# A hybrid encoder step on one core: the gated y normalised inside the SSD scan, B and C projected before xs, branch b begun in the last scan step

### What does this kernel compute?

```python
u = h @ w_in      # columns [pool_in | z | xBC | dt | gate_a | gate_b]
xbc_c = silu(causal_conv(xBC))                 # xs (2048), B (4 x 128), C (4 x 128)
y, h_last = ssd_scan(xs, dt, A, Bm, Cm, h0)    # chunks in order, a state handed on
y = (y + d_skip * xs) * silu(z)
yg = y.reshape(L, 4, 512)                      # 4 groups
yg = yg * rsqrt(mean(yg * yg, axis=-1) + EPS)  # the grouped RMSNorm
y = yg * norm_w
merged = sigmoid(g_a) * (a_out @ w_branch_a) + sigmoid(g_b) * (y @ w_branch_b)
x = x + gate1 * (merged @ w_out)               # then a SwiGLU and a final RMSNorm
```

### What does the change do?

- **Order of the xBC tiles.** B and C (tiles 16 to 23) are projected first, xs after them. The first scan step's chunks need B, C and the first four xs tiles, so SP waits for 6 stores of each of two buffers instead of 12, and loads chunk 0 while the other xs tiles are projected. PE does `ssd_tokens` of chunk 0 before the last xBC unit; DVE does `chunk_operands` and ACT the decays of chunk 0 before the last conv tile. The conv buffers `raw` and `cv` move to the place of the adaLN buffers, and their zeroing from POOL to DVE.
- **Thirds.** The first two thirds of the projection go ahead of the first step; each step's thirds are those of the next step, and the last step has none.
- **Norm in the scan.** After the gate, ACT squares the chunk, DVE reduces over the four tiles, PE sums over partitions by one product with ones (one step later, behind the turn), DVE and POOL make the rms, PE spreads it (end of the step; the bank 5 products of the next step wait for the chunk normed before), DVE multiplies the gated chunk, and only then SP stores it. `group_sum`, `spread_rms`, `group_variance`, `y_norm` and `tokens_rms` go. `norm_w` moves into the making of the high and low part (`y_high`, `y_low`).
- **Branch b.** y of group 0 is loaded back in the last scan group and split beside steps 33 and 34. The first piece of branch b stands in the last step in place of its thirds. The low parts of group 1 are made after the last piece of group 0.
- **In the step itself.** On DVE the order of joining y and carrying the state changes, PE's bank 7 product goes first, and the sample's start state is turned one step sooner. Loads of the pooled tiles and some weights change places in SP's queue.

```diff
@@ PE, end of xBC and the step @@
+            full_unit("xbc", 38, 66, 0, act_a)
             ssd_tokens(0, 0, 0)
+            full_unit("xbc", 39, 69, 1, act_a)
+            third_of(0, 0)
+            third_of(0, 1)
...
+            def ssd_square_sum(t, b=5):
+                pe.wait_ge(sum_ready, t + 2)
+                pe.matmul(PS[:, b, 2 * P:2 * P + 1], y_sum[:, :], ones[:, 0:1], start=True, stop=True).then_inc(ssd_n, 1)
+            def ssd_spread(t):
+                pe.wait_ge(rms_ready, t + 2)
+                pe.matmul(PS[:, 5, 0:CH], y_var[:, 1:2].broadcast_to([P, P]), ident[:, :], start=True, stop=True)\
+                  .then_inc(ssd_r, 1)
...
             ssd_products(g, j, k, c)
             if ahead:
                 ssd_tokens(*ahead)
-            third_of(b, 2 * k)
+                third_of(b, 2 * k + 2)
+            else:
+                branch_b(0, 0, 0)
...
             ssd_turn(g, j, k)
+            ssd_square_sum(t - 1)
...
-            third_of(b, 2 * k + 1)
+            if ahead:
+                third_of(b, 2 * k + 3)
+                ssd_spread(t - 1)
@@ DVE, the step, after joining y and the state @@
             if ahead:
                 chunk_operands(*ahead)
+            else:
+                branch_b_start()
+                branch_b_sums(0, 0, 0)
...
+            chunk_gate(t, g * 3 + j, k)
+            chunk_variance(t - 1)
...
+            chunk_square_sum(t)
+            if ahead:
+                chunk_norm(t - 1, (k + 2) % 3)
@@ DVE, last scan group and branch b @@
+                    if k:
+                        lo((g * 3 + j) * 2 + U_SSD + 1 + k, k - 1)
+                    if last and k < 2:
+                        y_low(0, 2 * k)
+                        y_low(0, 2 * k + 1)
...
+                if g == 0:
+                    for f in range(4):
+                        y_low(1, f)
@@ ACT, the step @@
+                    chunk_squares(b * 3 + k, k)
+                    if not (last and k == 2):
+                        copy_third(b, 2 * k + 3)
+                    if last and k < 2:
+                        for f in range(2):
+                            y_high(0, 2 * k + f)
@@ POOL @@
+            def chunk_rms(t):
+                pool.wait_ge(var_ready, t + 2)
+                pool.tensor_tensor(y_var[:, 1:2], y_var[:, 0:1], half[:, 0:1], ALU.pow).then_inc(rms_ready, 1)
...
+                chunk_rms(t - 1)
+                if t + 2 < GROUPS * NCH:
+                    causal(t + 2)
```

More of the change, by code:

```diff
@@ L1099, in _ @@
             e.then_inc(dt_cum, 1)
-            with pe.Fori(0, 12) as i:
-                for v in range(2):
-                    u = i * 2 + v
-                    full_unit("xbc", u + 16, u * 3, v, act_a)
             def ssd_tokens(g, j, k):
@@ L1503, in conv_tile @@
                         dve.tensor_scalar(cv[v][:, 0:T + 3], raw[v][:, 0:T + 3], tap,
-                                          cols_conv[:, ds(n_ + 4 * CT, 1)], ALU.mult, ALU.add).then_inc(cv_step, 1)
+                                          cols_conv[:, ds(tile + 4 * CT, 1)], ALU.mult, ALU.add).then_inc(cv_step, 1)
+            dve.sem_inc(yg_ready, 3)
             lo(17, 1)
-            with dve.Fori(0, 11) as i:
+            with dve.Fori(0, 4) as i:
                 for v in range(2):
-                    conv_tile(i * 2 + v, v, i)
-            conv_tile(22, 0, 11)
-            conv_tile(23, 1, 11, ahead=False)
+                    conv_tile(i * 2 + v, v, i, i * 2 + v + 16)
+            with dve.Fori(4, 11) as i:
+                for v in range(2):
+                    conv_tile(i * 2 + v, v, i, i * 2 + v - 8)
+            conv_tile(22, 0, 11, 14)
             def tokens_of(ap):
@@ L1567, in ssd_step, with three_chunks @@
                         dve.memset(state[:, :, :], 0.0).then_inc(state_ready, 1)
+                chunk_square_sum(t)
+                if ahead:
+                    chunk_norm(t - 1, (k + 2) % 3)
+            def three_chunks(g, j, first_c, ahead, last=False):
+                for k in range(3):
+                    ssd_step(g, j, k, first_c + k if first_c else 0, (g, j, k + 1) if k < 2 else ahead)
+                    if k:
[3 more added lines that the diff above has]
+                        y_low(0, 2 * k + 1)
@@ L1666, in means @@
                 assert count[0] == PL_DONE[j]
+            branch_b_sums(0, 0, 1)
+            chunk_norm(GROUPS * NCH - 2, 1)
+            chunk_variance(GROUPS * NCH - 1, 4)
+            branch_b_sums(0, 1, 0)
+            chunk_norm(GROUPS * NCH - 1, 2)
+            lo(U_B + 2, 0)
+            branch_b_sums(0, 1, 1)
+            for q in range(2):
+                dve.wait_ge(gp_store[q], 12 * 16)
+            tails_copied()
             dve.memset(pool_x[:, 0:PW], 0.0).then_inc(pl_set, 1)
             dve.wait_ge(pl_set, 1)
+            dve.wait_ge(y_last, 16)
@@ new lines, in _, with pooled_part, pooled_parts @@
+            for k in range(3):
+                dve.wait_ge(y_store[k], (12 - k // 2) * 16)
+            for q in range(2):
+                dve.wait_ge(edge_store[q], 16 * GROUPS)
+            def pooled_part(gi, m):
+                dve.wait_ge(pm_h, 2 * gi + m + 1)
+                hi_, lo_ = pooled[gi % 2]
+                dve.tensor_tensor(lo_[:, m, :], pooled_in[gi][:, m, :], hi_[:, m, :].bitcast(F32), ALU.subtract)\
+                   .then_inc(pm_l, 1)
+            def pooled_parts(gi):
+                for m in range(2):
+                    pooled_part(gi, m)
@@ new lines, in _ @@
+                        if piece == (1 if g else 4):
+                            means(2 * g)
+                        if piece == (3 if g else 6):
+                            window_sums(2 * g + 1)
+                        if piece == (4 if g else 7):
+                            means(2 * g + 1)
+                        if 0 < g < GROUPS - 1 and piece >= 4:
+                            y_low(g + 1, piece - 4)
+                        if g == GROUPS - 1 and piece >= 6:
+                            pooled_part(0, piece - 6)
@@ L1706, in a_lows @@
+                if g == 0:
+                    for f in range(4):
+                        y_low(1, f)
+            dve.sem_inc(mm_free["pool"], 3)
             def a_lows(gi):
@@ L1715, in _ @@
             lo(U_POOL + 1, 1)
-            pooled_parts(0)
             for gi in range(GROUPS):
```

592 lines of the change are left out of this document (297 added, 295 removed).

### What does the profiler show before the change?

The page is one execution under the profiler, slowest core; times in us unless marked ns, Lnnn a source line. Parts: engine busy times, 40 slices in busy tenths (PEclk is TensorE's granted clock), DMA queues, the critical chain, the costliest instruction groups (busy, mean ns, idle before and its releaser), DMA issues.

```text
span 2492.5 us, 36698 instructions
## 1 busy us (share of the span) xinstructions
PE 2334.4 (94%) x13811; PEld 2252.1 (90%) x13811; DVE 1269.8 (51%) x2056; ACT 623.7 (25%) x1007; POOL 104.9 (4%) x151
## 2 busy tenths in 40 slices
PE   5699999998899999998999897989999999999995
PEld 5599999998799999988999896879999999999995
DVE  6665544555566767635557545543334434333345
ACT  1423223432333232322121423221111111111111
POOL 0000000000111111101000000010000000000000
PEclk9699999999899999988999998999999999999997
DMA  6265523332555465642223333211111111111104
GB/s 192 71 192 161 169 65 89 89 97 83 176 180 178 157 191 179 199 133 86 87 87 120 108 132 127 85 55 48 42 42 42 42 50 42 42 42 44 48 25 152
DMA packets 319867, 258.75 MB, mean 104 GB/s; under 512 B 13443, under 2 KB 293701, under 8 KB 319807
## 3 DMA queue, kind: packets, MB, share of 16 engines
q1 hardware_dynamic: 263535, 204.11, 27.1%
q10 hardware_dynamic: 52368, 41.57, 5.3%
q0 software_dynamic: 3904, 12.26, 1.4%
HBM read 195.69 MB, written 62.21 MB: 103 GB/s over the span
## 4 chain that ended last, share of the span: by engine, by line
PE 50%; issue 43%; DVE 4%; ACT 1%; DMA 1%; POOL 1%; SPq 0%; ACTq 0%; DVEq 0%; POOLq 0%
PE PS L988 28%; PE PS L1144 11%; PE PS L1126 2%; PE PS L1194 2%; PE PS L1120 1%; PE PS L1123 1%; DVE ada_sum L1382 1%; DVE hf L1400 1%; PE PS L1110 1%; PE PS L1133 1%; PE PS L1029 1%; PE PS L1067 1%; DMA ada_first<-in_w_ada 0%; PE PS L1205 0%; DVE pool_s L1653 0%
## 5 line engine op out<-in xcount | busy, mean ns | idle before, releaser
L988 PE MATMUL PS<-act_a_hi,w_hi 128*128 128x364 f32 (+1 forms) x1344 | 448.4, 334 | 25.2 <-DVE act_a_lo L1613 15.1
L1340 DVE TENSOR_TENSOR w_lo<-w_raw,w_hi 128x1024 fp32r<-128x1024 f32 x156 | 195.5, 1253 | 493.8 <-ACT w_hi L641 492.1
L988 PE MATMUL PS<-act_a_lo,w_hi 128*128 128x364 f32 (+1 forms) x1344 | 445.4, 331 | 0.0
L988 PE MATMUL PS<-act_a_hi,w_lo 128*128 128x364 f32 (+1 forms) x1344 | 445.2, 331 | 0.0
L1286 PE MATMUL PS<-act_b_lo,w_hi 128*128 128x364 f32 (+1 forms) x1056 | 347.7, 329 | 0.0
L1286 PE MATMUL PS<-act_b_hi,w_hi 128*128 128x364 f32 (+1 forms) x1056 | 347.5, 329 | 0.0
L1286 PE MATMUL PS<-act_b_hi,w_lo 128*128 128x364 f32 (+1 forms) x1056 | 347.5, 329 | 0.0
L641 ACT ACTIVATE w_hi<-w_raw 128x1024 fp32r<-128x1024 f32 x156 | 164.7, 1056 | 488.0 <-PE PS L988 213.0
L988 PEld LDWEIGHTS PS<-act_a_hi,w_hi 128*128 128x128 f32 x1344 | 256.2, 191 | 27.8 <-DVE act_a_lo L1613 16.4
L988 PEld LDWEIGHTS PS<-act_a_lo,w_hi 128*128 128x128 f32 x1344 | 256.1, 191 | 0.0
L988 PEld LDWEIGHTS PS<-act_a_hi,w_lo 128*128 128x128 f32 x1344 | 255.9, 190 | 0.0
(11 more groups left out here) (249 smaller groups left out, 3442.2 us busy)
## 6 DMA issues: line engine op xcount, KB each, us to landing
w_raw<-in_w_in SPq DMA_DIRECT2D x64, 512.0 KB, 5.2
acs_in<-acs_c SPq DMA_DIRECT2D x36, 512.0 KB, 5.4
ada<-in_w_ada SPq DMA_DIRECT2D x16, 1024.0 KB, 7.4
gp_s<-gp ACTq DMA_DIRECT2D x24, 544.0 KB, 3.4
w_raw<-in_w_ffn_gate SPq DMA_DIRECT2D x22, 512.0 KB, 3.8
w_raw<-in_w_ffn_up SPq DMA_DIRECT2D x22, 512.0 KB, 3.8
w_raw<-in_w_ffn_down SPq DMA_DIRECT2D x22, 512.0 KB, 3.6
xs_in<-xs_c SPq DMA_DIRECT2D x36, 256.0 KB, 3.0
```

Of the source, the lines that this page charges most:

```text
L988: e = pe.matmul(PS[:, n, 0:w], wt[a], at_[b][:, o:o + w], start=(k == 0 and q == 0), stop=(k == len(steps) - 1 and q == 2))
L1340: dve.tensor_tensor(w_split[v][1][:, :], w_raw[v][:, :], w_split[v][0][:, :].bitcast(F32), ALU.subtract)\
```

### How long did it take before?

| what | value |
|---|---|
| time, median of 3 runs | 2496.25 us (2496.07 to 2497.07) |
| span of the profiled execution, first to last instruction | 2492.5 us |
| the profiled execution's own time | not given apart from its span |
| mean granted TensorE clock | 0.958 |
| instructions | 36698 |

### Faster or slower?

The kernel now needs 2.9% less time.

The changed kernel takes **2422.3 us** (median; 2420.6 to 2423.2) against 2496.2 of the kernel before on the same chip: a ratio of 0.9706, 95% interval 0.9692 to 0.972. Forecast were 2428.8 us and a range of 2414 to 2458. The profiled execution took 2420.6 us, its span is 2418.8, so 73.7 us less span than before where 67.5 were forecast. The 3.75 us that the table of before takes for what lies around the span are only in part that: each of the four executions here took 1.7 to 1.8 us more than its own span, and the rest is the distance of the profiled execution from the median.

The account below looks back on a forecast made before the run. PE, busy 94% of the span, was taken as the bound. Terms: -22.8 - 25.0 - 43.8 + 19.4 + 7.6 - 2.9 = -67.5, so span 2492.5 becomes 2425.0, plus 3.75 around it: 2428.8 us, range 2414 to 2458.

Parts of the forecast that it names:

- term 4: Scan: a sum (0.30 us) and a spread (0.24) added to each of 36 full PE steps, 19.4 us lost.
- Term 1: Between xBC and scan: chunk 0 prepared early, two thirds ahead of the step, 2.2 us wait left; gain 22.8 us.
- Term 2: Between scan and branch b: first piece follows the last step's products, 4.7 us idle left; gain 25.0 us.
- Term 3: Branch b, three later groups: sums, spread and slow products between pieces go, 14.6 us each; gain 43.8 us.
- term 5: Branch b, group 0 to 1: PE waits 7.9 us for low parts, plus 1.5 of low clock; 7.6 us lost.
- What is hidden: Scan: added DVE, ACT and POOL work lies beside PE's thirds; DVE busy 9.7 of 13.3 us a step.
- Term 6: Into the pooling mixer: one low part left after the last sum, 2.0 us instead of 4.9; gain 2.9 us.
- DVE's pace: Rival: in the scan DVE takes 13.7 us a step, 0.45 over PE; 2445 us (2440 to 2465), chance 0.14.
- the handshakes in series: Rival: scan steps of 15.8 us because the norm's hand-offs do not overlap DVE's work; 2520 us, chance 0.06.
- this rival: Branch b does not truly start in the last scan step; about 2440 us (2437 to 2447), chance 0.10.
- The rule against the change: Scan: POOL and two-SBUF-input DVE operations block each other; at most 2.3 us a step, DVE busy 12.0 of 13.3.

Follow-up runs that it names:

- experiment 1: Changed kernel with the early preparation of chunk 0 undone (load, tokens, operands and decays again behind the last xBC tile), tile order kept: 2443.6 us.
- experiment 6: Changed kernel with y's low parts for branch b made earlier, in three versions, each building on the one before: 2419.1, 2412.1 and 2401.6 us.
- experiment 2: Changed kernel without the normalisation of y in the scan (square, sums, power, spread and multiplication left out): 2405.0 us.
- experiment 5: Changed kernel with 24 unread single-column products added in group 1 of branch b: 2429.0 us in one block, 2427.3 us singly behind thirds of its products.
- experiment 3: Changed kernel with VectorE's sum over four tiles made three, four or five times in each scan step: 2422.8, 2451.5 and 2528.2 us.
- second version of experiment 6: Changed kernel with group 1's low parts spread over pieces 5 to 7, and group 0's first parts and branch b's banks earlier: 2412.1 us.
- experiment 4: Changed kernel with POOL's causal mask of the step after next moved ahead of its pow of the step before: 2421.3 us.

### Why was the prediction right, and by what it was off?

The time was right and so was the place of every term. The forecast was 6.5 us too long, and most of that is term 4. That it was not further off is in part luck: a gain of 3.3 us that no term had (in the mixer) and losses of 4.3 us that no term had either nearly cancel.

- **Term 1**, 22.8 forecast: about 24.2 by the trace. Two thirds do stand ahead of the step and PE waits 0.8 us, not 2.2. Undoing it alone cost 21.3 us (experiment 1).
- **Term 2**, 25.0 forecast: about 26.1. The stall is 3.3 us instead of 4.7. The slow clock behind it costs 7.76 - 6.04 = 1.7 in the first 36 products, by experiment 6, where I took 1.4.
- **Term 3**, 43.8 forecast: about 42.7. The sums, spreads and slow products of all three groups are gone; from the start of group 1 of branch b to that of group 2 are 51.5 us, 64.7 before, and the difference of 13.2 is 14.6 if the 1.4 of slow clock that term 5 counts is taken off it. The window sums of the pooling come up as a new wait in group 2 that costs about 1.1 us. No run tries this term alone, though it is the largest; it rests on the stretches.
- **Term 4**, 19.4 lost by forecast: 36 x (13.22 - 12.82) = 14.4. **This is the mis-sized term**: "A sum over partitions is one product with one column; 36 of them took 10.86, so 0.30 each." It costs 0.22 in a step (experiment 2), 0.21 single and 0.235 in a block (experiment 5). The duration came from a block that ran at a granted clock of 0.67, and I took it as the price in a scan at 1.00; the first 3.8 us of that same block, at 1.00, would have given 0.21 before any experiment. My lower bound of 0.15 was too low for another reason: it ran from one start to the next, which leaves out what falls into the row behind. The spread was 0.22 against 0.24. What is left between 0.44 and the 0.40 by which the step grew is time that PE idled in the scan before (456.28 of 458.10 us busy) and doesn't now.
- **What is hidden**: right in its result with two wrong sizes, a reduce of 1.09 for 0.68 and a pow of 0.55 for 1.10. VectorE is busy 346.9 us of 471, 9.6 us a step, and I had 9.7, since the faster two-operand operations nearly made up for the reduce. It could have taken some 2.6 us more a step (experiment 3).
- **Term 5**, 7.6 lost: about 7.2, the stall of 7.6 against 1.8 before and some 1.4 of slow clock. The wait is a matter of VectorE's order alone: experiment 6 removes it.
- **Term 6**, 2.9: 3.0 (4.9 to 1.9 us). Left out of it was the clock: the pooling mixer took 35.2 us at 0.85 before and 31.85 at 1.00 now, another 3.3 us. That this comes from the shorter pause is not shown, and one row speaks against it. The second version of experiment 6 has the same pause of 1.9 us, and its mixer, pause included, took 36.50 us at 0.91; the changed kernel's took 33.75 at 1.00 (1309.60 to 1343.35 us).
- **Sum.** 24.2 + 26.1 + 42.7 - 14.4 - 7.2 + 3.0 + 3.3 makes 77.7; the span fell by 73.7. Against these gains stand 1.4 us of a longer group 3 of branch b, 2.2 in the stages behind the mixer, and 0.7 by which the last xBC product ends later: 4.3, which is 0.3 more than is missing.
- **The rivals.** DVE's pace and the handshakes in series both fall with the scan at 471.00 of 471.00 and with experiment 3, which had to add more than 2.6 us a step before PE noticed. Branch b does start in the last step (the first products at 1094.1, 6.4 us behind the last third), and waits less than this rival asked for.
- **The rule against the change** was rightly given no price: the added pows do not lie beside two-operand operations (experiment 4 has the count). What I had not seen is that the masks, which come behind the pows, leave that place too, so these operations became faster (762 to 681 ns).

### What carries over to other kernels?

On an engine that is full, price each small instruction by what it adds from one repetition to the next, not by its own piece in the chain, and look up the granted clock of the stretch from which a duration is taken, cut at the points where that clock changes. An engine with free time can take more work at no cost up to a point that can be measured by repeating an instruction, and beyond that point a wait can cost more than its length: here 0.24 us more each, most of it overlap that is lost between products, and with waits of 1.56 us in each step about as much again as the waits, at a granted clock of 0.93. When work is moved on a queue to mend one wait, look at what now stands behind it, here the return of a DMA, before the gain is counted.

### What did the runs show of the hardware that I had not expected?

- A single-column f32 product costs TensorE 0.21 us even between full products, and shows as 0.12 in the chain of waits. In a block of them the clock falls with no pause before it: in the block of 36 of the kernel before it is 1.00 for the first 3.8 us (0.21 us each) and 0.50 for most of the rest (0.37), and the two levels, 0.165 and 0.30 us a product, show behind the block of 24.
- Waits of about 0.55 us in each step left the granted clock at 1.00, waits of about 1.56 us brought it to 0.93; the shorter ones still cost 0.24 us each beyond their length, where the 16 products behind them lose their overlap with those ahead. Single waits of 1.9 us between groups of branch b left it at 1.00.
- One mask of POOL can hold a VectorE operation for 0.89 us (1.57 for 0.68), and only every few steps; means of 716 (L1545) or 762 ns (L1547) in the kernel before were such a mixture.
- A reduce of 512 elements per partition to 128, read across four tiles, takes 1.09 us where an elementwise operation on the same 512 takes 0.68.
